# The low parts of the FFN weights move from GpSimd to VectorE

**Profile.** How to read it: one execution, slowest core, us unless ns; L and a number is a source line. 1 busy time by engine, 2 the same in 40 slices (tenths; PEclk the granted TensorE clock), 3 DMA queues, 4 the chain that set the end, 5 groups by cost and what they waited for, 6 DMA issues and landing times.

```text
span 622.0 us, 7129 instructions; the slowest of 8 cores (607.3 to 622.0 us)
## 1 busy us (share of the span) xinstructions
PE 525.0 (84%) x2531; PEld 404.7 (65%) x2531; DVE 488.9 (79%) x885; ACT 312.6 (50%) x479; POOL 243.0 (39%) x153
## 2 busy tenths in 40 slices
PE   5519979999999989999999997785787858888776
PEld 5517646678868855556888976543666857876535
DVE  0897686599769877594686789989578899999966
ACT  3235345443432267664265643765475838457444
POOL 0180000000002633399740185537036966465461
PEclk9999979998999985899999997968697969889697
DMA  8968450112111420000531268094336948676200
GB/s 254 313 208 252 150 189 0 68 67 69 68 67 68 153 85 1 1 2 9 194 96 65 82 208 314 9 311 195 138 119 222 342 189 310 227 275 229 110 1 17
DMA packets 12211, 88.28 MB, mean 142 GB/s; under 512 B 1472, under 2 KB 2384, under 8 KB 4752
## 3 DMA queue, kind: packets, MB, share of 16 engines
q1 hardware_dynamic: 11616, 86.09, 40.0%
q0 software_dynamic: 560, 1.74, 1.2%
HBM read 87.56 MB, written 0.26 MB: 141 GB/s over the span
## 4 chain that ended last, share of the span: by engine, by line
PE 59%; DVE 29%; DMA 7%; ACT 2%; issue 2%; SPq 1%; DVEq 0%; ACTq 0%
PE ps L1260 10%; PE ps L1261 9%; PE ps L1262 9%; DMA raw<-in_stream_dram 7%; PE ps L1465 3%; DVE A L2307 3%; DVE A L1930 3%; PE ps L1776 2%; PE ps L1492 2%; DVE Ar L2520 2%; PE ps L1530 2%; PE ps L1777 2%; PE ps L1491 2%; PE ps L1531 2%; PE ps L1532 2%
## 5 line engine op out<-in xcount | busy, mean ns | idle before, releaser
L1260 PE MATMUL ps<-Bh,whi 128*128 128x512 f32 (+2 forms) x208 | 88.2, 424 | 0.0
L1261 PE MATMUL ps<-Bl,whi 128*128 128x512 f32 (+2 forms) x208 | 83.0, 399 | 0.0
L1262 PE MATMUL ps<-Bh,wlo 128*128 128x512 f32 (+2 forms) x208 | 82.9, 399 | 0.0
L649 POOL COPY A<-A 128x1 f32<-128x1 f32 x4 | 2.7, 666 | 159.6 <-ACT A L912 142.5
L792 ACT ACTIVATE whi<-raw 128x2048 fp32r<-128x2048 f32 (+2 forms) x19 | 34.0, 1792 | 45.7 <-DMA raw<-in_stream_dram 45.6
L1260 PEld LDWEIGHTS ps<-Bh,whi 128*128 128x128 f32 (+2 forms) x208 | 39.5, 190 | 13.8 <-issue 5.2
L1262 PEld LDWEIGHTS ps<-Bh,wlo 128*128 128x128 f32 (+2 forms) x208 | 39.4, 189 | 9.7 <-issue 0.8
L1261 PEld LDWEIGHTS ps<-Bl,whi 128*128 128x128 f32 (+2 forms) x208 | 39.5, 190 | 9.2 <-issue 1.8
L1776 PE MATMUL ps<-hit,Ar 128*128 128x256 f32 (+1 forms) x92 | 35.1, 382 | 5.0 <-DVE Bl L2254 2.8
L1878 DVE TENSOR_TENSOR wlo<-raw,whi 128x2048 fp32r<-128x2048 f32 (+2 forms) x18 | 38.2, 2124 | 1.1 <-ACT whi L792 1.1
L2307 DVE SCALAR_TENSOR_TENSOR A<-A,vec 128x66 f32<-128x66 f32 x108 | 34.5, 384 | 0.0
(11 more groups left out here) (403 smaller groups left out, 1597.7 us busy)
## 6 DMA issues: line engine op xcount, KB each, us to landing
raw<-in_stream_dram SPq DMA_DIRECT2D x31, 1024.0 KB, 6.2
A<-in_stream_dram SPq DMA_DIRECT2D x6, 2048.0 KB, 9.2
Rf<-in_stream_dram SPq DMA_DIRECT2D x4, 2048.0 KB, 9.6
Bhf<-in_stream_dram SPq DMA_DIRECT2D x3, 2048.0 KB, 12.5
Blf<-in_stream_dram SPq DMA_DIRECT2D x3, 2048.0 KB, 11.4
A<-in_gate_dram SPq DMA_DIRECT2D x4, 1024.0 KB, 12.6
rawt<-in_stream_dram SPq DMA_DIRECT2D x2, 2048.0 KB, 8.7
R<-in_xT_dram SPq DMA_DIRECT2D x4, 512.0 KB, 8.3
```

The source lines that it names most:

```text
L1260: mm(dst, wh, xh, start=start, stop=False)
L1261: mm(dst, wh, xl, start=False, stop=False)
L1262: return mm(dst, wl, xh, start=False, stop=stop)
```

**Starting point.**

- median of 3 runs: 626.0 us (625.95 to 628.46)
- span of the profiled execution, slowest core (core 5): 622.0 us
- its own time: not listed; the median lies 4.0 us above the span
- spans of the 8 cores: 607.3 to 622.0 us
- busy, share of the span: PE / DVE / ACT / POOL: 84% / 79% / 50% / 39%
- chain that ended last, by engine: PE / DVE / DMA: 59% / 29% / 7%

**Task.**

```python
def conv_gated_ffn(xn, w_gate, w_up, dw_w, dw_b, w_down):
    g = causal_depthwise_conv(xn @ w_gate, dw_w, dw_b)
    return (jax.nn.gelu(g, approximate=True) * (xn @ w_up)) @ w_down
...
        h = h + rms_norm_2(ffn, g_ffn_post[i])
        e = rms_norm_2(p[i] @ w_ple_proj[i], g_ple[i])
        h = h + jax.nn.sigmoid(h @ w_ple_gate[i]) * e
```

**Modification.**

`shares(i)` gives VectorE both halves of every tail of the gate, up and down weights and GpSimd none. The shares of tails 17 and 18 stay, and so do the orders of all engines.

```diff
@@ shares(i)
             n = tails[i][1] * tails[i][2]
             first, second = halves(i)
-            if i == 1:
-                return [], [(0, first), (1, second)]
-            if i < NG:
-                return [(0, first)], [(1, second)]
-
             if i == NG + ND:
                 return [(1, slice(n * 3 // 4, n))], [(0, first), (1, slice(n // 2, n * 3 // 4))]
             if i == len(tails) - 1:
                 at, end = n // 4, n * 7 // 8
                 return [(0, slice(0, at)), (1, slice(n // 2, end))], [(0, slice(at, n // 2)), (1, slice(end, n))]
-            at = n * 5 // 8
-            return [(0, first), (1, slice(n // 2, at))], [(1, slice(at, n))]
+            return [(0, first), (1, second)], []
@@ VectorE, ahead of the loop over chunks
-            assert not shares(1)[0]
             tlo()
             for c in range(NG):
```

**Outcome.** Run time went down by 3.5%.

Four runs of the changed kernel took 601.6 to 607.8 us, median 604.9; four of the kernel before 626.0 to 628.6, median 627.2. The ratio is 0.965, with a 95% interval of 0.958 to 0.972. The profiled execution took 604.81 us; its slowest core is core 3, with a span of 603.0.

What follows compares the result with a forecast made beforehand. VectorE, held up by GpSimd's subtractions, was taken to bound about 467 to 594 us; 16.8 + 1.0 + 1.2 + 2.2 - 0.5 = 20.7 us off 622.0 gives 601.3, plus 4.0 is 605.3 us, range 601 to 612.5.

Steps and rivals of the forecast that it cites:

- Exclusion: VectorE instructions with two SBUF operands stand still until GpSimd's running subtraction ends; 43.2 us, gated(0) to last low part.
- D: Whole kernel: long VectorE rows have another cause and stay, so the added low parts make it slower, 656 us; chance 0.02.
- E: Whole kernel: no change, subtractions stay where they were or another engine holds the stage at today's length; chance 0.03.
- B: Gate loop: the weight stream becomes the bound, a tail taking 8.8 us instead of 6.72, 614 us; chance 0.05.
- Loop and down products on VectorE: From gated(0) to last low part: 43.2 us back, 26.4 added, net 16.8 saved, plus 1.0 of idle time.
- idle time: VectorE between gated(0) and last low part: 1.0 us of waiting for ScalarE counted as gone; other waits stay.
- Front: Before gated(0): 6.9 us of standing still back, tail 1's halves added, TensorE at lower clock; 1.2 us saved.
- End: After the last low part: TensorE, waiting for it, needs about 1.1 us instead of 3.3; 2.2 us saved.
- The variance: After the down products: GpSimd's first part of tail 17 still runs when the variance comes; 0.5 us lost.
- Rival C: End of down tails: GpSimd's 4.58 us tail 17 part starts before tail 16's last low part, 610 us; chance 0.05.
- TensorE's chunk: Gate loop: TensorE's 46 products a chunk at 0.119 us take 5.5 us, below VectorE's turn of 6.72.
- rival A: Loop and down products: TensorE's waits lower its clock, half of each chunk's products at the lower level, 611 us; chance 0.13.

Runs made afterwards that it cites:

- after_again: The changed kernel once more with nothing altered, on the chip of three later kernels; median 602.3 us, ratio to the kernel before 0.963.
- pool_writes_back: Changed kernel plus GpSimd filling a spare SBUF stretch with zeros twice beside each of tails 4 to 16, reading nothing; 607.0 us.

**Why the prediction came out as it did.**

The time, 605.3 us forecast and 604.9 measured, fits better than its terms do. On the profiled cores:

- **Exclusion, and that the change lifts it**: shown, by the two kernels that put GpSimd's work back and by the one that took it away. Rivals D and E are out, and B did not come: the turns stay at VectorE's 6.72 us.
- **Loop and down products on VectorE**, 16.8 + 1.0 = 17.8 us. Measured from gated(0) to the last low part: 105.95 before, 571.82 + 2.35 - 487.34 = 86.83 after, 19.1. The standing still of L2520 and L2535 came back as summed (12.9, and 10.0 - 1.4 = 8.6). Mis-sized were the idle time, by 0.4 (L2520's wait gave 0.6 of its 1.0; the wait for L1798, of which I wrote that it stays, gave 0.8), and the low parts, which cost some 0.8 less.
- **Front**, 1.2: 0.7 on these two cores, 1.2 between the medians of eight (29.5 and 28.3 us from the stage's start to gated(0)). It went as told: the 6.9 us came back (the first low part behind the statistics starts 18.3 us into the stage, where it was 25.2), TensorE waited 2.61 us for VectorE's first half of tail 1 (its L1524 at 479.46), then ran some 15 products at 0.21 us each, and VectorE waited 1.32 us for it. The sum left out tail 0's second half, 2.2 us more of VectorE there; it went into a wait for ScalarE (L1013) that shrank from 2.11 to 0.56.
- **End**, 2.2: 3.47 before, 576.03 - 574.17 = 1.86 after, so 1.6. The step that failed is that TensorE would be waiting for the last low part. On core 3, which set the time, it was busy 13.00 of 13 us at clock 0.81, and the chain runs on it. On the six cores at clock 1.00 the step held: busy 11.2 to 11.4 of the last 13 us, the lows 1.3 us after the last low part, where 1.1 was the forecast.
- **The variance**, -0.5: nothing was lost. GpSimd's part of tail 17 began at 573.47, 2.6 us ahead of the lows where I had 1, stood still itself behind tail 16's last low part (5.11 us for 4.58), and ended at 578.58, 0.43 ahead of the variance at 579.01. Rival C's margin was the 0.5 us given: tail 16's last low part, the second of the pair at 571.82, began near 573.0.
- **TensorE's chunk**, 5.5 us: 6.09 at clock 1.00, up to 6.82 at 0.81. This is the largest error, and the sum hid it because VectorE's 6.72 was still above the first and within 0.1 of the second; the turns stayed at 6.72 on the cores at 0.81 too. Of rival A's sign, chunks near 0.5, core 3 shows one stretch, 0.50 between 550 and 555 us; from 515 to 545 it stood at 0.81, and with that went the 0.6 us at the end (1.86 for the 1.3 of the cores at 1.00).
- **The stage as a whole** gave 21.4 us where the sum says 21.2. What agreed by luck is outside it: core 3 entered the stage 3.4 us later than core 5 of the kernel before did (entries lie between 443 and 459 us), the rest was 0.9 shorter, and 1.8 us lie around the span instead of the 4.0 that I took over from another execution.

Which core enters the stage last, and why by how much, was not studied.

**What to carry to other kernels.**

Where two engines share work and one's rows have lengths that make no sense, compare ends: if a short instruction always ends with the other engine's long one, the shared work may cost more than it saves, and all of it on the full engine may be faster, as here by 22 us. Before taking time off the engine that bounds, measure how long the next one takes in the same stage (here with a kernel that left the disputed work out) instead of counting its products: the gain ends there. What a step saves should be read per core and per stage, as the core that ends last is not the same one each time.

**What the runs showed of the hardware.**

The granted clock has, in the gate loop, stretches of a steady 0.81 that are not TensorE's waiting: in the changed kernel cores 2 and 3 have a mean of 0.84 and 0.85 between 505 and 535 us and the other six 0.98 or 1.00; in after_again it was cores 0 and 1, at 0.81 with TensorE busy all 30 us; in pool_writes_back none. TensorE's timeline on core 3 of the changed kernel, ahead of the fall and behind it:

```profile
509.23 0.28 PE L1524 MATMUL ps<-hit,Ar 128*96 128x256 f32 x1
509.35 0.28 PE L1525 MATMUL ps<-Ar 128*96 128x256 f32 x1
...
514.33 0.30 PE L1524 MATMUL ps<-Ar 128*96 128x256 f32 x1
514.46 0.30 PE L1525 MATMUL ps<-Rr,Ar 128*96 128x256 f32 x1
```

Products stand 0.12 us apart at 1.00 and 0.13 at 0.81, 12% more over a chunk (6.82 to 6.09), not the 23% of the clocks' ratio. The Trainium skill, TensorE: Matmul & The Clock Gate, section Seeing it yourself, tells of a current limiter that takes a whole die to 13/16 (0.81) of the clock; the 0.81 agrees, but here two of the four cores of a die had it and the other two did not. Its cause was not tried here.
